# A feed-forward on the unnormalised residual, with the mean square multiplied in later

## What was changed

The weighted residual, without the factor 1/rms, is split and goes into the first two up chunks. The last chunk of the output projection counts up `x_free` after each of its eight contraction steps, and the tiles of the feed-forward's operand are written over those of the projection's as they come free. The sums of squares go to TensorE after the fifth step of the first two up chunks, and the spread, now of the mean square itself, after the eighth; the ten idle products of this norm are gone. VectorE multiplies H by the mean square within the first group: four tiles before the hidden tiles, four between the first additions. The two norms that follow take an epsilon times the square of that mean square, which VectorE adds to the mean before the root. A number of semaphores that were used once are merged into two counters; the operations at those places are the same.

```diff
...
-        STD_NO = {0: 1, 1: 2, 3: 3, 2: 4, 4: 5, 5: 6, 6: 7}
-        split_seq = {k: n for n, k in enumerate([1, 3, 4, 5])}
+        DVE_ONCE = {n: i + 1 for i, n in enumerate(("consts", "first_w", "lam_sums", "rot_zero", "g_ready", "kdiff_ready",
+                                                    "kd_made", "st_ready", "gate_rows", "rows_ready", "cT_ready", "y_rstd"))}
+        PE_ONCE = {n: i + 1 for i, n in enumerate(("z_ready", "sv_t", "kt_done"))}
+        STD_NO = {0: 1, 3: 2, 2: 3, 4: 4, 5: 5, 6: 6}
+        USED_NO = {1: 1, 3: 2, 2: 3, 4: 4, 5: 5, 6: 6}
+        split_seq = {k: n for n, k in enumerate([3, 4, 5])}
...
+        var4, var_eps, mean4 = small[:, 0:4], {2: small[:, 4:8], 3: small[:, 8:12]}, small[:, 12:16]
+        var_all = tl(40)
...
-                act.wait_ge(s("sq_used"), STD_NO[k] - 1)
-                A_(std4, bank[7][:, 0:NB], ACT.Sqrt, scale=1.0 / D, bias=e).then_inc(s("std_ready"), 1)
+                if k == 3:
+                    act.wait_ge(s("mean_ready"), 1)
+                    A_(std4, mean4, ACT.Sqrt).then_inc(s("std_ready"), 1)
+                else:
+                    act.wait_ge(s("sq_used"), USED_NO[k])
+                    A_(std4, bank[7][:, 0:NB], ACT.Sqrt, scale=1.0 / D, bias=e).then_inc(s("std_ready"), 1)
...
-            def ffn1_group(g, chunk, last=False):
+            def weigh_hi(kt):
+
+                if kt < KT - 1:
+                    act.wait_ge(s("x_free"), kt + 1)
+                else:
+                    act.wait_ge(chunk_done, C_FF1)
+                act.wait_ge(H_added, kt + 1)
+                A_(xhi[:, kt, :], H[:, kt, :], ACT.Copy, scale=pc("norm_ff_w", kt)).then_inc(s("x_rounded"), 1)
+
+            for kt in range(KT):
+                weigh_hi(kt)
+            for kt in (KT - 2, KT - 1):
+                square(1, kt)
+
+            def ffn1_group(g, chunk, before_first=None, last=False):
 
                 hi(*chunk(0))
+                if before_first is not None:
+                    before_first()
...
-            norm(1, KT - 2)
-            ffn1_group(0, lambda j: (C_FF1 + j + AHEAD,))
+            def variance_out():
+
+                act.wait_ge(s("spread"), USED_NO[1])
+                A_(var_all, bank[6][:, :], ACT.Copy).then_inc(s("var_out"), 1)
+
+            ffn1_group(0, lambda j: (C_FF1 + j + AHEAD,), variance_out)
...
+                act.wait_ge(s("mean_ready"), 2)
+                A_(std4, mean4, ACT.Sqrt).then_inc(s("std_ready"), 1)
...
-                    if n and k in (1, 5):
+                    if n and k == 5:
...
-            for n in range(4, KT):
+            for n in range(4, KT - 1):
                 project(C_OUT1 + n, out1_bank(n)[:, :]).then_inc(chunk_done, 1)
-
-            def ffn_group(g, base, per, hb, hid0, first, filling=None, static=None, before_down=None, before_third=None, before_fourth=None):
+            wait_split(C_FF1 - 1)
+            for kt in range(KT):
+                ins = three(out1_bank(KT - 1)[:, :], *w(C_FF1 - 1, kt), xhi[:, kt, :], xlo[:, kt, :], kt == 0, kt == KT - 1)
+                ins.then_inc(s("x_free") if kt < KT - 1 else chunk_done, 1)
+
+            def ffn_group(g, base, per, hb, hid0, first, filling=None, static=None, before_down=None, before_third=None, before_fourth=None, between=None):
 
 
                 n1 = per - 2
                 c0, st = (g * per + base), static
                 if first:
-                    project_two(c0, [bank[0][:, :], bank[1][:, :]], filling, 2 if n1 == 2 else 0)
+                    project_two(c0, [bank[0][:, :], bank[1][:, :]], filling, 2 if n1 == 2 else 0, between)
...
-            norm(1, [(s("sw_mix"), NB)])
-            idle_products(2)
-            spread(1)
-            idle_products(3)
-            ffn_group(0, C_FF1, 4, H_base["FF1"], 0, True, 2, C_FF1)
+            def variance(kt):
+
+                if kt == 4:
+                    norm(1, [])
+                if kt == 7:
+                    spread(1)
+
+            pe.wait_ge(H_added, 6)
+            ffn_group(0, C_FF1, 4, H_base["FF1"], 0, True, 2, C_FF1, before_down=lambda: pe.wait_ge(s("var_out"), 1), between=variance)
...
+                diagonal(rstd4)
+
+            def diagonal(x):
+
                 for half in range(2):
                     V.tensor_tensor(diag[:, 2 * half * P:2 * (half + 1) * P].rearrange("p (b q) -> p b q", b=2),
                                     ident[:, :].unsqueeze(1).to_broadcast([P, 2, P]),
-                                    rstd4[:, 2 * half:2 * half + 2].unsqueeze(2).to_broadcast([P, 2, P]),
+                                    x[:, 2 * half:2 * half + 2].unsqueeze(2).to_broadcast([P, 2, P]),
                                     ALU.mult).then_inc(s("diag_ready"), 1)
+
+            def mean_square(k):
+
+                dve.wait_ge(s("sq_used"), USED_NO[k])
+                V.scalar_tensor_tensor(out=mean4, in0=bank[7][:, 0:NB], scalar=1.0 / D, in1=var_eps[k],
+                                       op0=ALU.mult, op1=ALU.add).then_inc(s("mean_ready"), 1)
...
+            def weigh_lo(kt):
+
+                dve.wait_ge(s("x_rounded"), 8 * 2 + kt + 1)
+                V.scalar_tensor_tensor(out=xlo[:, kt, :], in0=H[:, kt, :], scalar=pc("norm_ff_w", kt),
+                                       in1=xhi[:, kt, :].bitcast(F32), op0=ALU.mult, op1=ALU.subtract).then_inc(x_ready, 1)
+
             for kt in range(4, KT):
                 split_lo(1, kt, mixo[kt])
             for c in range(C_OUT1, C_FF1):
                 if c > C_OUT1:
                     lo(c + AHEAD)
                 n = c - C_OUT1
-                if n >= 3:
+                if 3 <= n < KT - 1:
                     sum_square(1, n - 2)
                 if n == KT - 1:
-                    sum_square(1, KT - 2)
+                    for kt in range(KT - 2):
+                        weigh_lo(kt)
                 dve.wait_ge(chunk_done, c + 1)
                 V.tensor_tensor(H[:, n, :], H[:, n, :], out1_bank(n)[:, :], ALU.add).then_inc(H_added, 1)
+            for kt in range(KT - 2, KT):
+                weigh_lo(kt)
+            for kt in range(KT - 3, KT - 1):
+                sum_square(1, kt)
...
-            norm(1)
-            ffn_group(0, C_FF1, 4, unit, lambda j: (C_FF1 + j + AHEAD,))
+
+            def var_scale(kt):
+
+                V.tensor_tensor(H[:, kt, :], H[:, kt, :], var_all, ALU.mult).then_inc(s("var_scaled"), 1)
+
+            def variance():
+
+                dve.wait_ge(s("sq_used"), USED_NO[1])
+                link(V.tensor_scalar(var4, bank[7][:, 0:NB], 1.0 / D, EPS1, ALU.mult, ALU.add))
+                diagonal(var4)
+                link(V.tensor_tensor(var_eps[2], var4, var4, ALU.mult))
+                link(V.tensor_scalar(var_eps[3], var_eps[2], EPS1 * EPS2, None, ALU.mult))
+                link(V.tensor_scalar(var_eps[2], var_eps[2], EPS1, None, ALU.mult))
+                dve.wait_ge(s("var_out"), 1)
+                for kt in range(4):
+                    var_scale(kt)
+
+            def scale_ahead(x):
+
+                if x < 4:
+                    var_scale(4 + x)
+                dve.wait_ge(s("var_scaled"), x + 1)
+
+            ffn_group(0, C_FF1, 4, unit, lambda j: (C_FF1 + j + AHEAD,), before_hidden=variance, before_add=scale_ahead)
...
+            def own_diag():
+
+                mean_square(2)
+                rstd_diag(2)
+
             take_sums(1)
+            mean_square(3)
             norm(3, before_use=gains)
             lo(C_FFA - 1 + AHEAD)
             ffn_group(0, C_FFA, 6, lambda x: gate_half[:, x:x + 1], lambda j: (C_FFA + j + AHEAD,),
-                      before_hidden=lambda: rstd_diag(2), before_add=own_scale)
+                      before_hidden=own_diag, before_add=own_scale)
...
```

More of the change, by code:

```diff
@@ L625, in _ @@
             act.dma_start(first_w, t["norm_mix_w"].rearrange("a (r p) -> (a r) p", p=P)).then_inc(s("ident_loaded"), 16)
-            act.wait_ge(s("consts"), 1)
+            act.wait_ge(s("dve_once"), DVE_ONCE["consts"])
             A_(small[:, 255:256], eps[:, 0:1], ACT.Sqrt)
@@ L635, in _ @@
             hi(0)
-            act.wait_ge(s("first_w"), 1)
+            act.wait_ge(s("dve_once"), DVE_ONCE["first_w"])
             for kt in range(KT):
@@ L655, in parameters @@
                 A_(wsq, wsq, ACT.Sqrt, bias=eps[:, 1:2])
-                act.wait_ge(s("lam_sums"), 1)
+                act.wait_ge(s("dve_once"), DVE_ONCE["lam_sums"])
                 A_(lam[:, 2:4], lam[:, 0:2], ACT.Exp).then_inc(s("act_once"), 1)
@@ L678, in soft_gate @@
             def soft_gate():
-                act.wait_ge(s("z_ready"), 1)
+                act.wait_ge(s("pe_once"), PE_ONCE["z_ready"])
                 for j in range(2):
@@ L689, in fetch_rotated @@
             def fetch_rotated():
-                act.wait_ge(s("rot_zero"), 1)
+                act.wait_ge(s("dve_once"), DVE_ONCE["rot_zero"])
                 act.wait_ge(s("in1_out"), in1_slot(10) + 1)
@@ L699, in key_decays @@
             def key_decays():
```

(72 more changed lines are left out.)

## What the kernel has to compute

```python
def rmsnorm(x, w):
    xf = x.astype(jnp.float32)
    y = xf * lax.rsqrt(jnp.mean(jnp.square(xf), axis=-1, keepdims=True) + EPS)
    return (y * w.astype(jnp.float32)).astype(x.dtype)
...
    h = h + jnp.concatenate([o_gla, o_swa], axis=-1) @ w_out
    f = rmsnorm(h, norm_ff_w)
    return h + jnp.square(jax.nn.relu(f @ w_ff1)) @ w_ff2
...
    return rmsnorm(h, final_norm_w)[:, N_META:]
...
        u = modulate(rmsnorm_2(h, g_ff1[l]), sh1, sc1)
        h = h + FFN_RES * gt1[:, None, :] * swiglu(u, w1_gate[l], w1_up[l], w1_down[l])
```

## The kernel as it stood

| | us |
|---|---|
| median of 3 runs | 1967.46 |
| lowest and highest run | 1964.45, 1968.41 |
| span of the profiled execution | 1964.0 |
| TensorE (PE) busy | 1935.7 (99%) |
| VectorE (DVE) busy | 1136.6 (58%) |
| ScalarE (ACT) busy | 755.6 (38%) |
| GpSimd (POOL) busy | 391.6 (20%) |

### One profiled run, no edit

One profiled execution on the slowest core, in us unless ns is written; L12 is line 12 of the kernel. 1 busy time (PEld: TensorE's weight loads), 2 busy tenths in 40 slices (PEclk: granted clock), 3 DMA queues, 4 the chain that ended last, 5 costly groups with the idle time before them and its releaser, 6 DMA issues.

```text
span 1964.0 us, 25435 instructions
## 1 busy us (share of the span) xinstructions
PE 1935.7 (99%) x9496; PEld 1564.5 (80%) x9496; DVE 1136.6 (58%) x1733; ACT 755.6 (38%) x1297; POOL 391.6 (20%) x342
## 2 busy tenths in 40 slices
PE   8999999999999999999999999999999999999998
PEld 6885678888887788888878987777677888888887
DVE  7667667666667656444465356666646564444444
ACT  7436433233325222222342244557756342222224
POOL 3001049999200596000000011101011000000000
PEclk9999999999999999999999999999999999999999
DMA  6321246666432565333345343333236322323231
GB/s 169 97 50 44 65 150 204 203 196 211 126 96 65 165 199 161 95 97 95 96 125 140 95 136 113 113 97 119 81 113 218 105 78 86 107 85 107 85 107 53
DMA packets 275182, 233.31 MB, mean 119 GB/s; under 512 B 16719, under 2 KB 248530, under 8 KB 274688
## 3 DMA queue, kind: packets, MB, share of 16 engines
q1 hardware_dynamic: 255792, 166.29, 28.9%
q0 software_dynamic: 17872, 61.60, 10.0%
q10 hardware_dynamic: 1440, 4.40, 1.0%
HBM read 215.14 MB, written 12.58 MB: 116 GB/s over the span
## 4 chain that ended last, share of the span: by engine, by line
PE 93%; DVE 3%; ACT 2%; issue 1%; DMA 0%; POOL 0%; SPq 0%; DVEq 0%; ACTq 0%
PE bank L1188 26%; PE bank L1190 26%; PE bank L1189 26%; PE bank L1194 2%; PE bank L1195 2%; PE bank L1748 1%; PE bank L1768 1%; PE bank L1650 1%; PE bank L1414 1%; PE bank L1900 1%; PE bank L1917 1%; PE bank L1253 1%; DVE wlo L2001 0%; PE bank L1462 0%; PE bank L1759 0%
## 5 line engine op out<-in xcount | busy, mean ns | idle before, releaser
L1188 PE MATMUL bank<-xhi,whi 128*128 128x512 f32 x1651 | 654.6, 396 | 0.1
L1190 PE MATMUL bank<-xhi,wlo 128*128 128x512 f32 x1651 | 644.4, 390 | 0.0
L1189 PE MATMUL bank<-xlo,whi 128*128 128x512 f32 x1651 | 642.9, 389 | 0.0
L2001 DVE TENSOR_TENSOR wlo<-stage,whi 128x1024 fp32r<-128x1024 f32 x309 | 400.4, 1307 | 196.6 <-ACT whi L586 196.3
L586 ACT ACTIVATE whi<-stage 128x1024 fp32r<-128x1024 f32 x309 | 321.4, 1051 | 402.0 <-PE bank L1190 369.4
L1188 PEld LDWEIGHTS bank<-xhi,whi 128*128 128x128 f32 x1651 | 310.2, 188 | 69.4 <-issue 5.2
L1190 PEld LDWEIGHTS bank<-xhi,wlo 128*128 128x128 f32 x1651 | 309.8, 188 | 67.0
L1189 PEld LDWEIGHTS bank<-xlo,whi 128*128 128x128 f32 x1651 | 310.3, 188 | 62.3
L2409 DVE SCALAR_TENSOR_TENSOR H<-bank,sc,H 128x512 f32<-128x512 f32 x304 | 218.5, 747 | 79.1 <-PE bank L1190 77.4
L1188 PE MATMUL bank<-hidhi,whi 128*128 128x512 f32 x554 | 218.2, 394 | 0.2 <-DVE hidlo L2007 0.2
L1190 PE MATMUL bank<-hidhi,wlo 128*128 128x512 f32 x554 | 217.3, 392 | 0.0
(11 more groups left out here) (461 smaller groups left out, 2056.7 us busy)
## 6 DMA issues: line engine op xcount, KB each, us to landing
arena<-in_w_ada POOLq DMA_DIRECT2D x72, 512.0 KB, 4.0
stage<-in_w_in SPq DMA_DIRECT2D x71, 512.0 KB, 3.9
stage<-in_w_ff SPq DMA_DIRECT2D x64, 512.0 KB, 4.7
stage<-in_w_gate SPq DMA_DIRECT2D x44, 512.0 KB, 4.5
stage<-in_w_up SPq DMA_DIRECT2D x44, 512.0 KB, 3.9
stage<-in_w_down SPq DMA_DIRECT2D x44, 512.0 KB, 4.0
stage<-in_w_proj_a SPq DMA_DIRECT2D x8, 512.0 KB, 5.3
stage<-in_w_proj_b SPq DMA_DIRECT2D x8, 512.0 KB, 4.8
```

What stands on the lines that cost most here:

```text
L1188: mm(out, sh, mh, start=start, stop=False, **kw)
L1189: mm(out, sh, ml, start=False, stop=False, **kw)
L1190: return mm(out, sl, mh, start=False, stop=stop, **kw)
L2001: V.tensor_tensor(wlo[:, static % SPLITS, :], stage[:, static % STAGES, :], whi[:, static % SPLITS, :].bitcast(F32), ALU.subtract).then_in ...
```

## Expected

TensorE, 99% busy, was taken to set the time, with VectorE ending the seam. The seam 2.3 us earlier, less about 0.25 in the next norm, nets 2.1 off 1967.46: 1965.4 us, between 1962.8 and 1968.2.

## On the chip

The edit cost 0.55% of the run time.

The changed kernel takes 1977.62 us (median; 1974.11 to 1979.01) against 1967.19 us for the kernel before in the same runs: a ratio of 1.0055, 95% interval 1.0044 to 1.0065, so 10.4 us slower. The profiled execution has a span of 1975.8 us against 1964.0, with TensorE busy for 1937.4 us (98%).

A forecast was written before the change was run, and what follows sets the result against it.

The forecast's parts named there:

- the products of the feed-forward go straight on behind the projection: At the seam: weighting the first residual tiles runs under the last projection chunk, so TensorE's products were expected to continue without a gap.
- sums and spread: On TensorE between the seam's products: sums 1.07 us, spread 1.15 us, the spread ending about 11.9 us after the seam's start.
- the price of 0.70 us for a scaling: VectorE before the first hidden tile: four scalings of H at 0.70 us each, taken as that of the low half.
- the low half behind them: VectorE at the end of the seam: the low half of the hidden tile, after the hidden operation, priced at 0.70 us.
- the four later scalings: VectorE in the first feed-forward group: the four remaining scalings of H were claimed to fit under the down products.
- The way to a slower time: GpSimd starts some 10 us earlier, overlaps VectorE's scalings; if these and additions run late, TensorE waits: 1969.5 us; slower's chance 0.08.
- The forecast's sum from the seam's start to the first product with the low half: Seam: spread's end 11.9, copy 0.6, four scalings 2.8, hidden operation and low half 1.4: 16.7 us, 2.3 us earlier than before.
- The next norm's extra step: In the next norm, the mean square becomes a VectorE step before the square root: 0.19 us, about 0.25 with a handover.

## Looking back

### Why the prediction was wrong

The forecast was 1965.4 us, 2 us faster than before; the kernel took 1977.62 us, 10.4 us slower. Below, the seam is the stretch from the end of the output projection's last product on, and its start is that end. The main cause: the change makes the feed-forward's operand earlier and so releases GpSimd's modulation work earlier, 3.7 us after the last product of the output projection instead of 15.9, and VectorE's new scalings of H, which read two tensors in SBUF, are held by it. They took 1.46 us each instead of 0.69, as the groups of the changed kernel from 250 to 300 us show (L2039 is the split of a weight chunk, L2508 the scaling, L2468 the addition of a down result; the second number behind the bar is the mean in ns):

```profile
L2039 DVE TENSOR_TENSOR wlo<-stage,whi 128x1024 fp32r<-128x1024 f32 x6 | 14.7, 2467 | 0.4 <-ACT whi L592 0.4
L2508 DVE TENSOR_TENSOR H<-H,arena 128x512 f32<-128x512 f32 x8 | 11.5, 1460 | 3.6 <-ACT arena L929 3.6
L2468 DVE SCALAR_TENSOR_TENSOR H<-bank,sc,H 128x512 f32<-128x512 f32 x8 | 5.6, 738 | 0.0
```

The additions (L2468) stand right between the scalings and took 0.74 us as ever: one of their two tensors lies in PSUM. Two runs show the cause from both sides. With GpSimd's start put behind the scalings, and nothing else changed, the kernel took 1965.89 us. With GpSimd left as it was and the scalings reading the same factor from PSUM, it took 1969.65 us. The kernel before took 1965.53 us beside them.

Point by point:

- That the products of the feed-forward go straight on behind the projection was right: no gap at 254.33 us, and sums and spread ended 12.2 us after the seam's start, against 11.9 forecast.
- The step that failed is the price of 0.70 us for a scaling: the forecast put four of them, 2.8 us, in front of the first hidden tile, as if GpSimd didn't run beside them. The price came from an operation of the kernel before that ran at 272.10 us, when GpSimd had not begun to compute (first operation at 273.71). The four in front of the hidden tiles took 6.18 us, not 2.8, and the low half behind them (0.70 forecast) and the weight split 1.43 and 3.38 us. So the first product that needs the low half came 21.2 us after the seam's start, against 16.7 forecast and 19.0 before.
- That the four later scalings fit under the first group's down products failed for the same reason: they took 5.3 us, and TensorE waited 3.6 us for the additions behind them.
- The way to a slower time was named, an earlier GpSimd over VectorE's scalings, but priced at 1969.5 us, 2 us over the kernel before, and left outside the range (up to 1968.2). The kernel before with GpSimd's start moved to 1.3 us after the seam's, without any of the change, took 1975.88 us, 10.3 us more: the low halves and weight splits with two SBUF inputs are held there, not the scalings alone. The changed kernel without its scalings still took 1967.98 us, 2.5 us more than the kernel before.
- The forecast's sum from the seam's start to the first product with the low half, 16.7 us, was right for a VectorE that GpSimd leaves alone: with GpSimd late that product came after 16.8 us. Two of its terms were off by 0.3 us and cancelled, which is luck: the spread ended after 12.2 us, not 11.9, and four scalings took 2.5 us, not 2.8. The second group came 2.5 us earlier than before, and yet at the end of the program that kernel can't be told from the one before (ratio 1.0001, 0.9992 to 1.001). Where the gain goes is open; in that profile the stretch from the next norm's sums to the sums of the norm behind it is 1.8 us longer than in the kernel before.
- The next norm's extra step was put at 0.25 us; from the first step behind the sums to the reciprocal it is 0.44 us after and 0.30 before, so 0.14 us. In the profile of the changed kernel that norm also ran at a granted clock of 0.61 against 1.00 before, and the stretch from its sums to those of the norm behind it took 2.7 us more. But so it did, at 0.61 too, in a profile of the kernel before with nothing but a later start of GpSimd, so it isn't laid to the change.
- The granted clock fell to 0.51 and 0.61 behind TensorE's waits of 6.5 and 3.6 us, which put products of 0.43 us there instead of 0.23. That is a consequence: with idle products filling the waits the clock stayed at 1.00 and the kernel still took 1976.58 us.

The SBUF — State Buffer page of the Trainium skill calls the shared interface an exclusive lock that the first comer keeps for a whole instruction (section SBUF: two separate sides). The trace agrees where it can be read: the weight split that began at 275.42 us beside a GpSimd operation ending at 277.72 ended 1.08 us after that, with 1.22 us of its own work, and six of the eight scalings ended 0.54 to 0.55 us after a GpSimd operation, with 0.69 us of their own. It held the other way too: a GpSimd operation that started at 283.54 us behind a VectorE weight split took 1.66 us instead of 1.13.

### What to carry to other kernels

A change that makes data ready earlier also releases whoever waits for that data: look up what the released engine does next and whether the path of the change now meets it. A price for a VectorE operation holds only for the company it was measured in; with two SBUF inputs beside a busy GpSimd count its price and up to one GpSimd operation more (2.4 to 2.7 us here), or give it one input in PSUM. Here an input in PSUM was worth about 6 us and one wait of GpSimd about 10, and the late start with the copy and the scalings moved behind the hidden tile made the same idea faster than the kernel before: 1962.74 us against 1966.01, and against 1964.19 for the kernel before with a late start alone.

### What was not expected of the hardware

A VectorE operation with one of two tensors in PSUM ran at its own speed beside GpSimd (0.678 us a scaling) while the same operation with both in SBUF took 0.68 to 2.83 us. Two SBUF inputs are not the only form that was held: a product of a 128x4 tile in SBUF with a constant (tensor_scalar, L2516) took 0.93 us in the changed kernel, ending 0.03 us after a GpSimd operation beside it, and 0.17 us with GpSimd late. And the kernel before was as sensitive as the changed one: with its start of GpSimd set only by a wait for data, GpSimd's first operation (273.71 us) came 0.9 us after the first hidden tile's low half was done; with GpSimd started 14 us earlier it took 10.3 us more.
